# A hybrid decoder step on eight cores: attention's transfers spread over its units, unit 0's scores moved ahead of the last gate-branch tile

## Chip, cores and metric

The kernel runs on all 8 cores of one Trainium2 chip. Each core computes 256 positions of the prompt and one of eight sample sequences; no data passes between cores, and the program is the same on all of them. The time is the device time of the slowest core, in microseconds. A verdict compares medians of runs.

## What is computed

One layer of a decoder with two head groups, then a gated feed-forward stage:

```python
h = rmsnorm(x, g_mix)
z = h @ w_in                       # recurrence input xa, gate branch ga, q, k, v (512 columns each)
ya = rg_lru(causal_dwconv(xa, 4)) * gelu(ga)
yb = attention(rope(q), rope(k), v)        # 8 heads of 64, three dilated windows:
                                           # (128, 1), (512, 4), (2048, 16), weighted by their denominators
x = x + concat[ya, yb] @ w_out
h = rmsnorm(x, g_ffn)
x = x + (gelu(causal_dwconv(h @ w_ffn_gate, 3)) * (h @ w_ffn_up)) @ w_ffn_down
y = rmsnorm(x, g_final)
```

The prompt has 2048 positions, D_MODEL is 1024, D_FF is 3072, all in fp32. The sample has 4 new positions for each of 8 sequences with a cache of 2048 keys and values. New keys, values and states are outputs too.

## The kernel before, in words

Each engine has a program of its own, written out by hand in one function per engine, and semaphores alone order them. There is no planner: the order of lines in a function is the order on that engine. All ordinary transfers are issued by SyncE (the first function), in the order of its lines; an issue that has to wait for a semaphore holds up every later one.

Products are computed in three fp32r matmuls, from a high and a low part of both operands (`product`, L1383 to L1385). A weight tile of 128 x 1024 is therefore loaded (`load_s`, into one of RAW = 4 buffers `w_raw`), split by ScalarE (high part, `split_s`, L521) and VectorE (low part, L874), and used by 24 matmuls (`stream_tile`). A load into a buffer waits until the low part of the tile four before it is made. The tiles are numbered: 0 to 3 queries, 4 to 7 the gate branch, 8 to 15 the out projection (AT_OUT = 8), 16 to 63 gate and up of the feed-forward stage (AT_GU = 16), then down.

The stages on a core: seven chunks of 256 past positions, then its own chunk with the sample (c = LAST); tiles 0 to 7; attention; out; feed-forward. The change lies at the end of tiles 4 to 7 and in attention.

Attention has TILES = 10 units: eight alike (UNITS, each 32 query positions of all heads, 640 keys, in two halves), then the halo (three positions before the core's own) and the sample. For unit u:

- TensorE: `scores(u)` (L1478, halo and sample L1501), into PSUM banks that the unit before used, so it waits for that unit's masking; `turn(u)` transposes the weights (L1559); `weigh(u)` multiplies with the values (L1585, halo and sample L1593) and counts `valued`; `turn_back(u)` (L1604).
- VectorE: `mask(u, half)` adds the mask to the scores (L1112, counts `masked`), then copies and scales.
- ScalarE: `probs(u, half)` takes exponentials (L705), then copies. Gelu and exponential are in different tables, and a table load (ACT_TABLE_LOAD) stands ahead of a function that the loaded table lacks.
- GpSimd: `roll_mask(u)` writes the unit's mask from a table (L1312 to L1316).
- SyncE: `load_values(u)` loads the unit's values in four DMAs of scattered rows (L399 to L402), into one of three buffers, once `weigh(u - 3)` is done.

On TensorE the loop does scores(i + 1), turn_back(i - 2), weigh(i - 1), turn(i). Ahead of it come the four gate-branch tiles and then scores(0). `turn(0)` waits until all four gelus of the gate branch have read their banks. `queries(m)` on VectorE rotates half the queries after `take_pair` on ScalarE; scores(0) needs both, and all keys.

Before, SyncE issues around attention: keys; values of unit 2; tiles 8 to 11; both masks; values of units 3 to 7, with the key stores (`o["k"]`, `o["k_smp"]`) behind unit 6's; x (`x1`, for the residual) when `ya` is done; then the LRU state and tiles 12 onward. The outputs `conv_a`, `lru_h`, `k`, `k_smp` count on `stored`, 16 each.

Of the kernel before, what the change touches and what calls it, by code (L numbers as in the profile page):

```python
# [36 lines left out]
JT = D_LRU // P  # L37
# [24 lines left out]
NEAR = P  # L62
# [29 lines left out]
def build(nc, a, o):  # L92
    with ExitStack() as ctx:
# [246 lines left out]
        def _(e):  # L340
# [16 lines left out]
            def load_s(n):  # L357
                if n >= RAW:
                    e.wait_ge(s_lo_done, n - RAW + 1)
                e.dma_start(w_raw[n % RAW][:], a["w"][n]).then_inc(s_loaded[n % RAW], 16)  # L360
# [80 lines left out]

            e.wait_ge(roped, 2 * NC + 2)
            load_values(2)
            for n in range(AT_OUT, AT_OUT + RAW):
                load_s(n)
            e.wait_ge(gx_done, NC)
            e.wait_ge(i_done, NC)
            e.dma_start(msk_halo[:], a["mask_halo"]).then_inc(msk_loaded[0], 16)
            e.dma_start(msk_smp[:], a["mask_smp"]).then_inc(msk_loaded[1], 16)
            for u in range(3, UNITS):  # L450
                load_values(u)
                if u == 6:
                    e.dma_start(o["k"], kd[:, :, NEAR:]).then_inc(stored, 16)
                    e.dma_start(o["k_smp"], ks_new[:]).then_inc(stored, 16)
            e.wait_ge(ya_done, 3)
            e.dma_start(x1[:], a["x_own"]).then_inc(x1_loaded, 16)
            e.dma_start(o["lru_h"], h_out[:]).then_inc(stored, 16)
            for n in range(AT_OUT + RAW, STREAM):
                load_s(n)
            e.wait_ge(f_saved, 2 * FT)  # L460
            e.dma_start(o["conv_f"], f_out[:]).then_inc(stored, 16)
# [10 lines left out]
        def _(e):  # L472
# [220 lines left out]
            split_s(5)  # L693
            split_s(6)
            take_pair(2 * NC + 1, W, (s_done, 4), -SCALE)
            for j in range(JT):
                e.wait_ge(s_done, JT + j + 1)
                e.activation(gl[:, j], ps[:, 4 + j, 0:W], ACT.Gelu_apprx_tanh).then_inc(gelu_done, 1)
                if j == 0:
                    split_s(7)  # L700

            def probs(u, half):
                e.wait_ge(masked, sets(u - 1) + half + 1)
# [24 lines left out]
            for i in range(-1, TILES + 2):  # L728
                if 0 <= i - 2 < TILES:
                    take_yb(i - 2)  # L730
                if i + 1 < TILES:
                    probs(i + 1, 0)
                if 0 <= i < TILES:
                    take_near(i)
                if i + 1 < UNITS:
                    probs(i + 1, 1)
                if i == 5:
                    e.wait_ge(ya_done, 3)
                    e.activation(y_hi[:, 0:JT], ya[:], ACT.Copy).then_inc(yhi_done, 1)
                if i == UNITS + 1:  # L740
                    e.wait_ge(yb_done, UNITS)
                    e.activation(y_hi[:, JT:, OWN], yb[:, :, OWN], ACT.Copy).then_inc(yhi_done, 1)
                if i in EARLY_SPLITS:
                    split_s(AT_OUT + EARLY_SPLITS.index(i))
# [20 lines left out]
                e.activation(uc[f % 2][:], uc[f % 2][:], ACT.Gelu_apprx_tanh).then_inc(gelu2, 1)  # L765

            def split_ff(f):
                e.wait_ge(ff_done, f + 1)
                e.activation(ff_hi[:, f], ffr[f % 2][:], ACT.Copy).then_inc(ffhi_done, 1)

# [44 lines left out]
        def _(e):  # L815
# [278 lines left out]
            split_s(5)  # L1094
            queries(0)
            split_s(6)
            split_s(7)
            queries(1)

            def mask(u, half):  # L1100
                e.wait_ge(scored, u + 1)
# [83 lines left out]

            def after_out(d):
                e.wait_ge(s_done, AT_OUT + d + 1)
                e.wait_ge(x1_loaded, 16)
                e.tensor_tensor(x1[:, d], ps[:, d % 4, 0:W], x1[:, d], ALU.add).then_inc(x1_done, 1)

            def split_h2(d):
# [41 lines left out]
                e.tensor_tensor(ffr[f % 2][:], uc[f % 2][:], ps[:, 2 + f % 2, 0:W], ALU.mult).then_inc(ff_done, 1)  # L1233

            def split_ff(f):
                e.wait_ge(ffhi_done, f + 1)
                e.tensor_tensor(ff_lo[:, f], ffr[f % 2][:], ff_hi[:, f].bitcast(F32), ALU.subtract).then_inc(fflo_done, 1)

# [32 lines left out]
        def _(e):  # L1271
# [61 lines left out]
            e.wait_ge(gx_done, NC)  # L1333
            e.wait_ge(i_done, NC)
            e.wait_ge(mtab_loaded, 16)
            for u in range(UNITS):
                roll_mask(u)

# [42 lines left out]
        def _(e):  # L1381
# [78 lines left out]
            def scores(u):  # L1460
# [8 lines left out]
                def middle(rows, j, g):  # L1469
                    return kf2[rows, :, j, 32 * g:32 * g + 32]  # L1470
# [1 line left out]
                def far(rows, j, g, a_):  # L1472
                    return kf3[rows, :, j].rearrange("p c (a b n) -> p a b c n", a=STEP2, b=STEP2)[:, 2 * a_:2 * a_ + 2, g]

                def both_halves(out, at_, n, j, keys_):
                    for half in range(2):
                        rows = slice(HD * half, HD * half + HD)
                        last = e.matmul(unit_banks(u, half)[32 * j:32 * j + 32, at_:at_ + n], qb[rows, j, u], keys_(rows), start=True, stop=True)  # L1478
                    return last

                lo = first_col(u)
                if u < UNITS:
                    for j in range(JT):
                        both_halves(None, lo, DENSE, j, lambda rows: kd[rows, j])
                    for j in range(JT):
                        both_halves(None, 512, N2, j, lambda rows: middle(rows, j, u // 2))
                    for j in range(JT):
                        last = both_halves(None, 512 + N2, 2 * N3, j, lambda rows: far(rows, j, u // 2, u % 2))
                else:
                    out, every = unit_banks(u, 0), slice(0, P)  # L1490
                    if u == HALO_T:
# [51 lines left out]
                stream_tile(n, ps[:, n, 0:W], h_hi[c % 2], h_lo[c % 2], True, True)  # L1543
            for j in range(JT):
                e.wait_ge(raw_out, 2 * LAST + 1 + j // 2)
                stream_tile(JT + j, ps[:, 4 + j, 0:W], h_hi[c % 2], h_lo[c % 2], True, True)
            scores(0)

            def turn(u):
                if u == 0:  # L1550
# [265 lines left out]
```

## Time and profile before

| what | us |
| --- | --- |
| median of 3 runs (lowest, highest) | 653.28 (651.3, 654.15) |
| the profiled execution | 653.19 |
| its span, first to last instruction, slowest core (7) | 651.4 |
| spans of the eight cores | 641.3 to 651.4 |
| TensorE busy in the span | 619.5 |
| VectorE, ScalarE, GpSimd busy | 464.2, 368.3, 118.1 |

The rows below are of the slowest core unless they say otherwise. A timeline row is: start, duration (of the whole merged group), engine, line, operation, output <- inputs, shape, count, and in brackets the idle time of the engine just before and what ended it. "issue" there means that the profile shows nothing that the engine waited for. PE is TensorE (PEld its weight loads), DVE VectorE, ACT ScalarE, POOL GpSimd, SPq the issues of SyncE.

### The profile page before, as it was taken

What the parts mean: (1) busy time and instruction counts of PE and PEld (TensorE: products, weight loads), DVE (VectorE), ACT (ScalarE), POOL (GpSimd) and SP (SyncE); (2) the same over time, 40 slices, a digit from 0 to 9 for tenths busy, and PEclk for the clock granted to TensorE, in tenths of its full rate; (3) what the DMA queues carried; (4) which work ended last, traced back from release to release, by engine and by line L of the source; (5) the groups of instructions that cost most, each with busy time, mean ns of one, the idle gap of its engine ahead of it and who ended that gap; (6) DMA issues with size and microseconds to landing.
All of it is one profiled execution on the core that took longest, in us unless ns stands there. A gap on an engine that the chain in (4) does not pass through costs nothing.

```text
span 651.4 us, 13576 instructions; the slowest of 8 cores (641.3 to 651.4 us)
## 1 busy us (share of the span) xinstructions
PE 619.5 (95%) x5593; PEld 584.7 (90%) x5593; DVE 464.2 (71%) x730; ACT 368.3 (57%) x626; POOL 118.1 (18%) x179
## 2 busy tenths in 40 slices
PE   3999999999999999999998879999999999999994
PEld 2989999898999989896996657999999999999994
DVE  4886996969597787966587663777777777764432
ACT  5678565556756547373855473665555555554430
POOL 0071010101010010100111100233433344301121
PEclk9999999999999999999999898899999999999997
DMA  8913202121210202039785581456666565656501
GB/s 238 308 32 131 80 1 85 61 83 64 82 65 29 85 37 82 1 111 284 243 278 160 151 231 36 146 164 203 183 178 181 177 187 176 184 192 190 177 32 66
DMA packets 32982, 87.87 MB, mean 135 GB/s; under 512 B 6292, under 2 KB 10772, under 8 KB 31896
## 3 DMA queue, kind: packets, MB, share of 16 engines
q1 hardware_dynamic: 32488, 86.47, 42.6%
q8 instruction: 44, 0.72, 0.5%
q10 hardware_dynamic: 432, 0.54, 0.4%
q14 instruction: 18, 0.15, 0.1%
HBM read 77.45 MB, written 9.54 MB: 134 GB/s over the span
## 4 chain that ended last, share of the span: by engine, by line
PE 90%; DMA 4%; issue 2%; ACT 1%; DVE 1%; SPq 0%; POOLq 0%; POOL 0%; DVEq 0%
PE ps L1383 28%; PE ps L1385 27%; PE ps L1384 27%; DMA w_raw<-in_w 2%; PE ps L1585 2%; PE ps L1478 2%; PE ps L1559 2%; DMA xh<-in_x_past 1%; PE ps L1501 1%; DVE wv_lo L870 1%; PE ps L1593 1%; PE ps L1394 0%; PE ps L1604 0%; ACT sq_first L627 0%; ACT xc L578 0%
## 5 line engine op out<-in xcount | busy, mean ns | idle before, releaser
L1383 PE MATMUL ps<-h_hi,w_hi 128*128 128x256 f32 (+1 forms) x512 | 146.5, 286 | 11.3 <-DVE w_lo L1026 11.3
L1383 PE MATMUL ps<-h_hi,s_hi 128*128 128x262 f32 x512 | 147.3, 288 | 0.0
L1385 PE MATMUL ps<-h_hi,s_lo 128*128 128x262 f32 x512 | 146.2, 286 | 0.0
L1384 PE MATMUL ps<-h_lo,s_hi 128*128 128x262 f32 x512 | 146.0, 285 | 0.0
L1385 PE MATMUL ps<-h_hi,w_lo 128*128 128x256 f32 (+1 forms) x512 | 145.9, 285 | 0.0
L1384 PE MATMUL ps<-h_lo,w_hi 128*128 128x256 f32 (+1 forms) x512 | 145.5, 284 | 0.0
L874 DVE TENSOR_TENSOR s_lo<-w_raw,s_hi 128x1024 fp32r<-128x1024 f32 x88 | 108.0, 1231 | 27.6 <-ACT s_hi L521 27.6
L521 ACT ACTIVATE s_hi<-w_raw 128x1024 fp32r<-128x1024 f32 x88 | 92.2, 1052 | 37.9 <-PE ps L1385 37.9
L1383 PEld LDWEIGHTS ps<-h_hi,w_hi 128*128 128x128 f32 x512 | 98.5, 192 | 11.6 <-DVE w_lo L1026 11.6
L1384 PEld LDWEIGHTS ps<-h_lo,w_hi 128*128 128x128 f32 x512 | 98.9, 193 | 0.0
L1385 PEld LDWEIGHTS ps<-h_hi,w_lo 128*128 128x128 f32 x512 | 98.2, 192 | 0.0
L1384 PEld LDWEIGHTS ps<-h_lo,s_hi 128*128 128x128 f32 x512 | 97.8, 191 | 0.0
L1383 PEld LDWEIGHTS ps<-h_hi,s_hi 128*128 128x128 f32 x512 | 97.4, 190 | 0.2 <-issue 0.2
L1385 PEld LDWEIGHTS ps<-h_hi,s_lo 128*128 128x128 f32 x512 | 97.4, 190 | 0.0
L1371 POOL TENSOR_TENSOR uc<-uc,rstd 128x262 f32<-128x262 f32 x24 | 41.9, 1745 | 86.1 <-ACT uc L765 86.1
L1383 PE MATMUL ps<-wv_hi,h_hi 128*128 128x512 f32 (+1 forms) x136 | 54.5, 400 | 0.2 <-DVE wv_lo L870 0.2
L1383 PE MATMUL ps<-ff_hi,s_hi 128*128 128x262 f32 x192 | 54.6, 285 | 0.0
L1385 PE MATMUL ps<-ff_hi,s_lo 128*128 128x262 f32 x192 | 54.6, 284 | 0.0
L1384 PE MATMUL ps<-ff_lo,s_hi 128*128 128x262 f32 x192 | 54.6, 284 | 0.0
L1384 PE MATMUL ps<-wv_lo,h_hi 128*128 128x512 f32 (+1 forms) x136 | 53.6, 394 | 0.0
L1385 PE MATMUL ps<-wv_hi,h_lo 128*128 128x512 f32 (+1 forms) x136 | 53.6, 394 | 0.0
L1329 POOL TENSOR_SCALAR r_<-r_ 128x1024 f32<-128x1024 f32 (+1 forms) x8 | 8.4, 1053 | 177.8 <-DVE t_ L892 177.8
(225 smaller groups left out, 1143.2 us busy)
## 6 DMA issues: line engine op xcount, KB each, us to landing
w_raw<-in_w SPq DMA_DIRECT2D x99, 512.0 KB, 4.6
xh<-in_x_past SPq DMA_DIRECT2D x6, 1024.0 KB, 4.9
keys_of_window<-rot SPq DMA_DIRECT2D x7, 512.0 KB, 2.7
values_of_window<-vst SPq DMA_DIRECT2D x14, 256.0 KB, 3.1
kf<-keys_of_window SPq DMA_DIRECT2D x5, 512.0 KB, 8.0
rope<-in_rope_past SPq DMA_DIRECT2D x7, 256.0 KB, 3.5
ks<-in_cache_k SPq DMA_DIRECT2D x4, 448.0 KB, 6.9
va<-values_of_window SPq DMA_DIRECT2D x8, 192.0 KB, 5.0
```

Of the source, the lines that this page charges most:

```text
L521: e.activation(s_hi[slot(n)][:], w_raw[n % RAW][:], ACT.Copy).then_inc(s_hi_done, 1)
L870: e.tensor_tensor(lo[:, :, at_], w_raw0[t % RAW0][:], hi[:, :, at_].bitcast(F32), ALU.subtract).then_inc(w0_lo, 1)
L874: e.tensor_tensor(s_lo[slot(n)][:], w_raw[n % RAW][:], s_hi[slot(n)][:].bitcast(F32), ALU.subtract).then_inc(s_lo_done, 1)
L1329: e.tensor_scalar(r_[:, :, 0:n], r_[:, :, 0:n], -1.0, 1.0, ALU.mult, ALU.add).then_inc(a_done, 1)
L1371: e.tensor_tensor(uc[f % 2][:], uc[f % 2][:], rstd2[:], ALU.mult).then_inc(ucr, 1)
L1383: e.matmul(out, st_hi, mv_hi, start=first, stop=False)
L1384: e.matmul(out, st_hi, mv_lo, start=False, stop=False)
L1385: return e.matmul(out, st_lo, mv_hi, start=False, stop=last)
L1478: last = e.matmul(unit_banks(u, half)[32 * j:32 * j + 32, at_:at_ + n], qb[rows, j, u], keys_(rows), start=True, stop=True)
L1501: last = e.matmul(out[32 * j:32 * j + 32, at_:at_ + n], qz[:, j, u - UNITS], keys_(j), start=True, stop=True)
L1559: ins = e.transpose(to, pm[u % 2][half][:, P * i:P * i + P], ident[:])
L1585: last = e.matmul(ps[32 * j:32 * j + 32, 6, HD * half:HD * half + HD], pt[u % 2][:, P * to + 32 * j:P * to + 32 * j + 32], v[:, P * j + HD ...
```

## The change

SyncE issues tile 8 after unit 2's values, then tiles 9 and 10 behind the values of units 3 and 4, the masks behind those of units 5 and 6, tile 11 behind unit 7's. x goes in four DMAs of a quarter: two when `ya` is done, then, when unit 6 is weighed, tile 12 and the other two. When unit 7 is weighed come tiles 13 to 15, then the LRU state and the key stores, then tiles 16 onward. The masks no longer wait for the gates of the recurrence.

TensorE does scores(0) ahead of gate-branch tile 3 of 0 to 3. ScalarE does the first three gelus, unit 0's exponentials, the last gelu; tile 7 is split ahead of the gelus. VectorE does queries(1) ahead of tile 7's split. GpSimd's mask copies wait for six tile splits. ScalarE and VectorE wait for four stores ahead of the first feed-forward split, since the stored keys lie where its product goes. `both_halves` loses an unused argument.

```diff
@@ SyncE
             load_values(2)
-            for n in range(AT_OUT, AT_OUT + RAW):
-                load_s(n)
-            e.wait_ge(gx_done, NC)
-            e.wait_ge(i_done, NC)
-            e.dma_start(msk_halo[:], a["mask_halo"]).then_inc(msk_loaded[0], 16)
-            e.dma_start(msk_smp[:], a["mask_smp"]).then_inc(msk_loaded[1], 16)
+            load_s(AT_OUT)
             for u in range(3, UNITS):
                 load_values(u)
+                if u in (3, 4):
+                    load_s(AT_OUT + u - 2)
+                if u == 5:
+                    e.dma_start(msk_halo[:], a["mask_halo"]).then_inc(msk_loaded[0], 16)
                 if u == 6:
-                    e.dma_start(o["k"], kd[:, :, NEAR:]).then_inc(stored, 16)
-                    e.dma_start(o["k_smp"], ks_new[:]).then_inc(stored, 16)
+                    e.dma_start(msk_smp[:], a["mask_smp"]).then_inc(msk_loaded[1], 16)
+                if u == 7:
+                    load_s(AT_OUT + 3)
             e.wait_ge(ya_done, 3)
-            e.dma_start(x1[:], a["x_own"]).then_inc(x1_loaded, 16)
+            for i in range(4):
+                if i == 2:
+                    e.wait_ge(valued, UNITS - 1)
+                    load_s(AT_OUT + RAW)
+                e.dma_start(x1[:, 2 * i:2 * i + 2], a["x_own"][:, 2 * i:2 * i + 2]).then_inc(x1_loaded, 16)
+            e.wait_ge(valued, UNITS)
+            for n in range(AT_OUT + RAW + 1, AT_GU):
+                load_s(n)
             e.dma_start(o["lru_h"], h_out[:]).then_inc(stored, 16)
-            for n in range(AT_OUT + RAW, STREAM):
+            e.dma_start(o["k"], kd[:, :, NEAR:]).then_inc(stored, 16)
+            e.dma_start(o["k_smp"], ks_new[:]).then_inc(stored, 16)
+            for n in range(AT_GU, STREAM):
                 load_s(n)
@@ ScalarE
-            for j in range(JT):
+            split_s(7)
+
+            def gate_branch(j):
                 e.wait_ge(s_done, JT + j + 1)
                 e.activation(gl[:, j], ps[:, 4 + j, 0:W], ACT.Gelu_apprx_tanh).then_inc(gelu_done, 1)
-                if j == 0:
-                    split_s(7)
+
+            for j in range(JT - 1):
+                gate_branch(j)
...
                 if i + 1 < UNITS:
                     probs(i + 1, 1)
+                if i == -1:
+                    gate_branch(JT - 1)
...
             def split_ff(f):
+                if f == 0:
+                    e.wait_ge(stored, 16 * 4)
@@ VectorE
             split_s(6)
+            queries(1)
             split_s(7)
-            queries(1)
...
-                e.wait_ge(x1_loaded, 16)
+                e.wait_ge(x1_loaded, 64)
...
             def split_ff(f):
+                if f == 0:
+                    e.wait_ge(stored, 16 * 4)
@@ GpSimd
             e.wait_ge(mtab_loaded, 16)
+            e.wait_ge(s_lo_done, 6)
             for u in range(UNITS):
                 roll_mask(u)
@@ TensorE
                 e.wait_ge(raw_out, 2 * LAST + 1 + j // 2)
+                if j == JT - 1:
+                    scores(0)
                 stream_tile(JT + j, ps[:, 4 + j, 0:W], h_hi[c % 2], h_lo[c % 2], True, True)
-            scores(0)
```

## Rows read from the trace of the kernel before

**Rows 1.** The page: busy time, and the queues with packets, MB, share.

```profile
PE 619.5 (95%) x5593; PEld 584.7 (90%) x5593; DVE 464.2 (71%) x730; ACT 368.3 (57%) x626; POOL 118.1 (18%) x179
...
q8 instruction: 44, 0.72, 0.5%
```

**Rows 2.** Span and mean granted clock of the cores.

```profile
core 2: 641.3 us, clock 0.996
...
core 7: 651.4 us, clock 0.984
```

**Rows 3.** Timeline of TensorE in attention, from unit 3's scores to the sample's.

```profile
356.71 0.51 PE L1478 MATMUL ps<-kd,qb 64*32 64x384 f32 x1
360.63 0.65 PE L1478 MATMUL ps<-kd,qb 64*32 64x384 f32 x8 [3.41 <-issue]
...
366.37 0.88 PE L1478 MATMUL ps<-kd,qb 64*32 64x384 f32 x16
...
370.47 0.88 PE L1478 MATMUL ps<-kd,qb 64*32 64x384 f32 x16
...
379.15 0.88 PE L1478 MATMUL ps<-kd,qb 64*32 64x384 f32 x16
...
381.84 0.25 PE L1585 MATMUL ps<-va,pt 128*32 128x64 f32 x3 [0.45 <-issue]
...
383.99 0.43 PE L1501 MATMUL ps<-kd,qz 128*32 128x128 f32 x8
...
389.54 0.32 PE L1585 MATMUL ps<-vd,pt 128*32 128x64 f32 x1 [3.53 <-issue]
...
393.71 2.37 PE L1501 MATMUL ps<-ks,qz 128*32 128x512 f32 x16
```

**Rows 4.** TensorE's waits: us in total, times, longest.

```profile
PE ps L1478 <- DVE st L1112: 2.1, 2, 1.7
```

**Rows 5.** Windows: length, busy us of PE, PEld, DVE, ACT, POOL, granted clock, DMA share, GB/s.

```profile
352.00:360.60 8.60, 4.80 (x144) 3.34 (x142) 6.71 (x18) 5.07 (x12) 1.43 (x4) 1.00 1.02 348
...
381.84:389.50 7.66, 4.17 (x126) 3.37 (x126) 3.73 (x10) 4.75 (x10) 0.00 (x0) 0.92 0.98 312
389.54:395.00 5.46, 5.46 (x76) 4.07 (x80) 1.47 (x4) 0.87 (x2) 0.00 (x0) 0.50 0.09 32
361.00:364.00 3.00, 3.00 (x84) 2.08 (x72) 1.18 (x3) 0.70 (x2) 0.00 (x0) 0.50 0.50 131
366.40:374.60 8.20, 8.02 (x276) 6.08 (x276) 7.71 (x21) 6.36 (x15) 1.16 (x3) 1.00 0.48 128
376.50:381.40 4.90, 4.89 (x167) 3.64 (x167) 4.54 (x10) 4.55 (x10) 0.00 (x0) 1.00 0.76 196
```

**Rows 6.** Timeline of SyncE's issues in attention.

```profile
348.30 2.38 SPq L360 DMA_DIRECT2D w_raw<-in_w  x4
```

**Rows 7.** TensorE's waits on core 2.

```profile
PE ps L1478 <- issue: 2.0, 1, 2.0
```

**Rows 8.** Timeline of ScalarE around the last gelu.

```profile
346.80 0.39 ACT L698 ACTIVATE gl<-ps 128x262 f32<-128x262 f32 x1 [2.53 <-PE ps L1385]
347.21 1.28 ACT L705 ACT_TABLE_LOAD   x1
349.02 0.83 ACT L705 ACTIVATE pm<-pm,st 128x640 f32<-128x640 f32 x1 [0.53 <-DVE st L1112]
```

**Rows 9.** Timeline of VectorE: a split beside GpSimd's copies, and the head.

```profile
326.21 1.52 DVE L874 TENSOR_TENSOR s_lo<-w_raw,s_hi 128x1024 fp32r<-128x1024 f32 x1
...
338.01 1.22 DVE L874 TENSOR_TENSOR s_lo<-w_raw,s_hi 128x1024 fp32r<-128x1024 f32 x1
...
342.63 0.75 DVE L956 STREAM_SHUFFLE sh<-raw 128x524 f32<-128x524 f32 x1
...
345.35 1.16 DVE L1007 TENSOR_TENSOR qb<-raw,sh 128x256 f32<-128x256 f32 x2
...
348.15 0.82 DVE L1112 CUSTOM_DVE_ANT_0 pm<-ps,msk 128x640 f32<-128x640 f32 x1 [1.64 <-PE ps L1478]
```

More of the change, by code:

```diff
@@ L1473, in far, with both_halves @@
                     return kf3[rows, :, j].rearrange("p c (a b n) -> p a b c n", a=STEP2, b=STEP2)[:, 2 * a_:2 * a_ + 2, g]
-                def both_halves(out, at_, n, j, keys_):
+                def both_halves(at_, n, j, keys_):
                     for half in range(2):
@@ L1483, in scores @@
                     for j in range(JT):
-                        both_halves(None, lo, DENSE, j, lambda rows: kd[rows, j])
+                        both_halves(lo, DENSE, j, lambda rows: kd[rows, j])
                     for j in range(JT):
-                        both_halves(None, 512, N2, j, lambda rows: middle(rows, j, u // 2))
+                        both_halves(512, N2, j, lambda rows: middle(rows, j, u // 2))
                     for j in range(JT):
-                        last = both_halves(None, 512 + N2, 2 * N3, j, lambda rows: far(rows, j, u // 2, u % 2))
+                        last = both_halves(512 + N2, 2 * N3, j, lambda rows: far(rows, j, u // 2, u % 2))
                 else:
```

## The prediction

> **What bounds it.** I read the page first: TensorE is busy 619.5 us of a span of 651.4 [rows 1], so a gain has to come from time in which TensorE stands still or runs slowly. The spans of the cores come second: 651.4 us on the slowest, 641.3 on the fastest, at granted clocks of 0.984 and 0.996 [rows 2]. The program is the same on every core, so 10 us of the slowest core's time is no work at all. The third view is TensorE in order of time in attention [rows 3]. Among its eight alike units the clean period is 4.10 us, 366.37 to 370.47, from one unit's scores to the next. The other stretches are longer:
>
> - Unit 3 starts its scores at 356.71, then TensorE stops 3.41 us for "issue", which is nothing that the profile shows, and unit 4 begins at 366.37: 9.66 us for 4.10, so 5.56 lost.
> - Units 5 and 6 together take 8.68 (370.47 to 379.15) for 8.20: 0.48 lost.
> - Unit 7 takes 4.84, with a stop of 0.45: 0.74 lost.
> - From the halo's scores at 383.99 to the sample's at 393.71 is 9.72, with a stop of 3.53. The stretch has a little less work than a unit, so 5.62 lost.
>
> The two long stops cost 2 us more than they last because the clock falls behind them: it reads 0.50 from 361 to 364 and from 389.54 to 395 [rows 5]. 1.3 us of the sample's scores lie in that too: another 0.65.
>
> Behind the stops are thus 5.56 + 0.48 + 0.74 + 5.62 + 0.65 = 13.05 us. Beside them, the head: the scores of units 1 and 2 wait for the masking of the unit before, 2.1 us in two waits, the longer 1.7 [rows 4].
>
> **What the stops are.** They come in the middle of runs of matmuls that wait for no semaphore. From the third to the fourth, 381.84 to 389.5, the window counts 126 matmuls and 126 weight loads [rows 5], 252 instructions. The instruction queue moved 44 packets for 5593 matmuls and as many loads [rows 1], 254 instructions a packet. So I read a stop as the place where one packet of TensorE's program ends and the next has not come. A unit uses up a bit over one packet in 4.10 us. In the other stages a packet lasts longer (11186 instructions in 651 us are 15 us a packet on average), so a full queue costs nothing there.
>
> The late packets meet a full data queue. In 352 to 360.6 the DMA share is 1.02 at 348 GB/s, in 381.84 to 389.5 it is 0.98 at 312; with 0.48 the period is clean, with 0.76 a packet is a little late [rows 5]. SyncE filled it: four weight tiles at 348.30 [rows 6] with both masks behind them, and ahead of the second long stop, in the order of the code, the key store, unit 7's values, all of x and two tiles. By their shapes a tile (128 x 1024 fp32) is 0.52 MB, the masks 0.33 and 0.46, x 1.07, the key store 0.52, one unit's values (256 rows of 512) 0.52.
>
> **The change, part by part.** *Transfers.* All bytes stay. Of the four tiles at 348.30 one stays ahead of unit 3, one each goes behind the values of units 3, 4 and 7. The masks go behind the values of units 5 and 6. x goes in two halves, the first behind unit 7's tile, the second behind the tile that waits for unit 6's weighing. The key store goes into the out projection. The queue then gets, with each unit's values, 1.05 MB (units 3 and 4), 0.85, 0.98, then 1.57 (values, tile, half of x), then 1.05 (tile, half of x), then two tiles.
>
> How late a packet is at each load: at values alone nothing (128 GB/s in 366.4 to 374.6). At 196 GB/s over 4.9 us, 0.96 MB, unit 7 lost 0.74. At 2.4 and 3.0 MB (312 and 348 GB/s over 7.66 and 8.6 us) the loss was 5.6 [rows 3, 5]. For the five groups near 1 MB I take 0.4 each, between the 0 of the clean unit and unit 7's 0.74, since a packet is not always asked for when the queue is fullest: 2.0 (0 to 3.7). For the 1.57 MB the nearest row is unit 7's again, by bytes 1.2; its ends are 0 and the second stop's 5.62. The last two tiles come beside the halo and the sample, where the loss had ended after 393.71: 0. Sum 3.2, between 0 and 9.3. I expect no fall of the clock: core 2's stop at unit 3 lasted 2.0 us [rows 7], and its mean clock is 0.996 [rows 2].
>
> The moved loads are in time: the tiles for out are issued two units or more before their splits, the masks about four units before they are used, x only after the sample. The key store then lies beside out's matmuls, where a packet lasts long; without that cover its 0.52 MB would cost what unit 7 lost, 0.74, once. ScalarE's and VectorE's new wait for four stores stands ahead of the first gated product; behind it is everything of the feed-forward stage, but the stores go out during out's first tiles, two stages of tiles earlier. Nothing.
>
> *Head.* The scores of unit 0 move ahead of the last gate tile. A gate tile takes 2.92 us (one gelu's wait for it, 2.53, and the gelu, 0.39 [rows 8]). In it VectorE can mask unit 0, two passes from 348.15 at 0.82 [rows 9], so the wait of 1.7 goes. For that the second query rotation must be done when the third gate tile ends, 343.8 (one tile ahead of the last gelu's 346.80). Before, it ran from 342.63 to 346.5; now it follows the split of 338.01 at once, from 339.2 to 343.1 [rows 9]. But GpSimd's mask copies, which now wait for six splits, fall beside the query rotations. Beside them a split took 1.52 us instead of 1.22 [rows 9]; three to four such operations would cost 1.0, so TensorE waits 0 to 0.4 there.
>
> ScalarE pays: gelu, exponential, gelu, exponential need two more table loads of 1.28 [rows 8]. Behind the last gelu unit 1's exponentials are queued, and unit 0's transposes wait for it. In the times of before: the last tile runs 345.1 to 348.05, unit 1's scores to 349.4. VectorE masks unit 0 from 345.2, ScalarE follows with two exponentials of 0.83 [rows 8] and ends them at 347.8, loads to 349.1, does the gelu to 349.5, loads to 350.8. The transposes want the gelu at 349.4: 0.1. They end at 350.7, but unit 1 is masked at 351.0: 0.3. So of 2.1 some 1.5 is gained. Ends: 2.1 with no new wait, and minus 0.5 if both loads (2.56) fell on TensorE.
>
> **Sum.** The profiled execution took 653.2 us, its span 651.4 and 1.8 around it; the median of the runs is 653.3. 653.2 - 1.5 - 13.05 + 3.2 = 641.85, so 641.9.
>
> **Rivals.**
>
> - *No packet is late any more.* 653.2 - 1.5 - 13.05 = 638.6. For it: at a share of 0.76 the loss was only 0.74. Against: 0.48 went in units 5 and 6 at hardly more than values. 0.12.
> - *One long stop stays.* The 1.57 MB group does what the second stop does now, 5.6 with its slow clock instead of 1.2: 646.3, and 648.0 with 0.74 at the other five. For it: tile and half of x are issued right behind the values. Against: that stop had 2.4 MB. 0.17.
> - *The stops are not the data queue's.* If a packet is asked for many units ahead, what fills the queue while a unit runs cannot hold TensorE up, and the stops have another cause, tied to these places in the program. Then they stay and only the head gains: 651.7, no change by measurement. For it: the profile names no releaser. Against: the loss follows the share in four places. 0.05.
> - *Slower: the queue no longer drains.* Values and a tile are 1.05 MB in 4.10 us, 256 GB/s, and the full queue moved 312 to 348 [rows 5]. If values, which are scattered rows, use more of it than their bytes say (128 GB/s at 0.48 would be 267 at 1.0), it stays full from unit 3 on. Each of seven packets is then late as the two are now, 7 x 5.6 = 39.2, and the time is 677.9. It decides at 14.55 / 7 = 2.1 us a unit. Against: unit 7 carried 0.96 MB and lost 0.74. 0.04.
>
> The third has a rule behind it. The Trainium skill, "Runtime: NRT & Kernel Launch", section "Instruction fetch mechanics", gives TensorE room for 2048 instructions, refilled in blocks of 256. The packets agree with the blocks (254 instructions by the count above). With the room, an estimate from that page is eight blocks in hand, and the result would be the third rival's.
>
> **Numbers.** The forecast has 0.60 (its own range 639.5 to 645), what is left 0.02. From 637.8 to 648 lie the forecast, most of the first rival and of the second. 0.5% is 3.3 us, about what a measurement can tell from no change. Faster than 650.0 are the forecast and the first two rivals, 0.89; within, the third and a rest, 0.06; slower, the fourth and a rest, 0.05.
>
> **What would show it.** Right: TensorE's stops for "issue" in attention fall from 7.4 us to 2 to 4 in all, none over 2.5; the clock reads 1.00 through all units; periods are 4.1 to 4.9, the longest behind unit 7's values; unit 1's scores follow the last gate tile with no wait; two more table loads of 1.28. Wrong: a stop of 3 us or a clock of 0.50 between the units; stops at the same places with an idle queue; TensorE waiting over 0.5 for the queries or for the last gelu; a wait for a weight tile in out.

## The result and the profile after

The changed kernel takes 648.6 us (median), 653.7 before it on the same chip: a ratio of 0.9915, 95% interval 0.9895 to 0.9935. It is faster by 5 us (0.85%; the interval leaves out 1) where 11 were forecast, and lies 0.6 us above the range. The profiled execution took 648.74. In some executions, one of seven here (657.86 us), the cores of one die ran longer at a lower granted clock: medians in this document count them, ratios, intervals and spans do not.

The first view is the page with its busy times and the instruction queue: the work is the same [rows 1], so what was gained is idle time.

```profile
PE 615.1 (95%) x5593; PEld 581.1 (90%) x5593; DVE 463.3 (72%) x730; ACT 370.9 (57%) x628; POOL 116.5 (18%) x179
...
q8 instruction: 44, 0.72, 0.5%
```

Span and clock of the cores, to be set against [rows 2]:

```profile
core 4: 646.9 us, clock 0.991
...
core 6: 640.4 us, clock 0.991
...
die 0 (median of its cores): 641.6 us, clock 0.993
die 1 (median of its cores): 641.7 us, clock 0.992
```

The slowest core is 5 us above the median of its own die and of the other. TensorE's timeline on that core, from the head to the sample's scores, answers to [rows 3]:

```profile
347.71 0.88 PE L1497 MATMUL ps<-kd,qb 64*32 64x384 f32 x16
...
350.80 0.88 PE L1497 MATMUL ps<-kd,qb 64*32 64x384 f32 x16 [0.42 <-DVE st L1128]
...
354.64 0.88 PE L1497 MATMUL ps<-kd,qb 64*32 64x384 f32 x16
...
359.79 0.21 PE L1605 MATMUL ps<-vb,pt 128*32 128x64 f32 x1 [2.22 <-issue]
...
361.18 0.88 PE L1497 MATMUL ps<-kd,qb 64*32 64x384 f32 x16
...
365.28 0.88 PE L1497 MATMUL ps<-kd,qb 64*32 64x384 f32 x16
...
370.00 0.36 PE L1605 MATMUL ps<-vd,pt 128*32 128x64 f32 x10 [2.13 <-issue]
...
371.81 0.88 PE L1497 MATMUL ps<-kd,qb 64*32 64x384 f32 x16
...
376.07 0.88 PE L1497 MATMUL ps<-kd,qb 64*32 64x384 f32 x16
...
379.26 0.25 PE L1605 MATMUL ps<-va,pt 128*32 128x64 f32 x3 [0.94 <-issue]
...
381.41 0.42 PE L1520 MATMUL ps<-kd,qz 128*32 128x128 f32 x8
...
386.14 0.22 PE L1605 MATMUL ps<-vd,pt 128*32 128x64 f32 x1 [2.70 <-issue]
...
387.67 2.37 PE L1579 MATMUL ps<-ident,pm 128*128 128x128 f32 x10
...
389.96 1.71 PE L1520 MATMUL ps<-ks,qz 128*32 128x512 f32 x16
```

The two long stops of before are four of 0.94 to 2.70 us, and a wait of 0.42 is left of the head's 2.1 [rows 4]. The periods from unit 3 on are 6.54, 4.10, 6.53, 4.26, 5.34, and 8.55 for the halo. Behind the last stop the transposes take 2.37 us for the 1.31 of a clean unit: the clock fell behind it to 0.50, 1.2 of 2.4 GHz (window below).

The waits of the same core, in all and the longest:

```profile
PE ps L1605 <- issue: 8.0, 4, 2.7
...
PE ps L1497 <- DVE st L1128: 0.4, 1, 0.4
```

Windows (busy us of each engine, clock, DMA share, GB/s) over unit 3's period, unit 7's, the last stop and what follows it, to be set against [rows 5]:

```profile
354.64:361.18 6.54, 4.32 (x141) 3.14 (x140) 4.08 (x11) 3.00 (x9) 0.97 (x4) 1.00 0.56 169
376.07:381.41 5.34, 4.40 (x140) 3.27 (x140) 3.66 (x8) 3.85 (x10) 0.00 (x0) 1.00 0.88 240
...
384.00:386.00 2.00, 0.00 (x0) 0.00 (x0) 0.17 (x2) 0.92 (x2) 0.00 (x0) 1.00 0.00 0
387.00:389.60 2.60, 2.60 (x34) 2.43 (x27) 0.29 (x1) 0.35 (x2) 0.00 (x0) 0.50 0.31 66
```

Two things stand in them. Unit 3 lost 2.44 us at 169 GB/s, less than the 196 at which unit 7 of before lost 0.74 [rows 5]: the mean load of a period does not tell how late a packet is. And TensorE stood still until 386.14 while the data queue had moved nothing since 384.

The packets of the instruction queue (q8) are dated in the same trace, and they say what TensorE waited for. From 379.26, where it went on behind the stop before, to 383.68 no packet of q8 moved, but 478 of data did, 1.13 MB. From 383.68 to the end of the stop at 386.14 one packet of q8 moved, and hardly any data:

```profile
q1 hardware_dynamic: 478, 1.13, 77.9%
```

```profile
q8 instruction: 1, 0.02, 2.5%
q1 hardware_dynamic: 3, 0.00, 0.3%
```

That packet moved from 383.69 to 384.69, and TensorE went on 1.45 us later. It is the same everywhere: in all the traces of this document 304 stops for "issue" between unit 0's scores and the out projection last over 0.3 us, and each ends 1.1 to 1.7 us behind the end of a packet of q8. From the end of the third stop on this core to the end of the fourth TensorE goes through 126 matmuls and 126 weight loads, and twice that between the ends of the stops ahead of them, so one packet or two. The stops are late packets of the program, then. What is late is the start of the transfer, here 4.4 us behind the moment when TensorE began the packet before; the transfer itself takes about 1 us (a median of 0.96 to 1.09 in each run).

SyncE's issues show what lies ahead of a packet in unit 3: behind unit 0's weighing (unit 3's values go into unit 0's buffer) the values and tile 9 go out in 2.2 us, 1.05 MB at once.

```profile
353.53 0.30 SPq L399 DMA_DIRECT2D va<-values_of_window  x1
...
355.28 0.43 SPq L360 DMA_DIRECT2D w_raw<-in_w  x1
...
377.02 1.27 SPq L360 DMA_DIRECT2D w_raw<-in_w  x1
378.33 0.91 SPq L460 DMA_DIRECT2D x<-in_x_own  x2
```

The head on ScalarE, to be set against [rows 8]: exponentials of unit 0, table load, last gelu, table load, unit 1's exponential.

```profile
347.30 1.28 ACT L709 ACT_TABLE_LOAD   x1
348.59 0.39 ACT L709 ACTIVATE gl<-ps 128x262 f32<-128x262 f32 x1
349.00 1.28 ACT L717 ACT_TABLE_LOAD   x1
350.29 0.83 ACT L717 ACTIVATE pm<-pm,st 128x640 f32<-128x640 f32 x1
```

### The profile page after: what moved, and what is told of

It reads as the page before. It is cut to its first block, busy times and chain, and to the rows that moved or that the text cites. A ratio compares the mean times of both kernels' runs of the same rounds, so it can differ in the third digit from the quotient of the medians.

```text
span 646.9 us, 13584 instructions; the slowest of 8 cores (640.4 to 646.9 us)
## 1 busy us (share of the span) xinstructions
PE 615.1 (95%) x5593; PEld 581.1 (90%) x5593; DVE 463.3 (72%) x730; ACT 370.9 (57%) x628; POOL 116.5 (18%) x179
## 4 chain that ended last, share of the span: by engine, by line
PE 91%; DMA 4%; issue 2%; ACT 1%; DVE 1%; SPq 0%; POOLq 0%; POOL 0%; DVEq 0%
PE ps L1402 28%; PE ps L1404 28%; PE ps L1403 28%; DMA w_raw<-in_w 2%; PE ps L1605 2%; PE ps L1497 2%; PE ps L1579 2%; DMA xh<-in_x_past 1%; DVE wv_lo L886 1%; PE ps L1613 1%; PE ps L1413 0%; PE ps L1520 0%; PE ps L1624 0%; ACT sq_first L636 0%; ACT xc L587 0%
```

## The experiments

One measure serves all runs: the **lost time** of a core, from unit 3's scores to the sample's, less 24.48 us (five clean periods of 4.10 and the halo's 3.98). On the core above it is 35.32 - 24.48 = 10.84; on the slowest core before, 12.5. "Mean core" and "slowest" are spans, averaged over the executions of a kernel. Lost time is from the profiled execution, mean of its eight cores and the largest. Each ratio is to the kernel before, run beside it on the same chip.

| kernel | median us | ratio, interval | mean core, slowest | lost: mean, largest |
| --- | --- | --- | --- | --- |
| before | 653.7 | 1 | 646.6, 651.4 | 10.1, 12.5 |
| changed | 648.6 | 0.9915, 0.9895 to 0.9935 | 642.5, 646.1 | 7.2, 10.8 |
| head alone | 650.85 | 0.9962, 0.9944 to 0.9979 | 644.2, 649.1 | 9.8, 15.6 |
| transfers alone | 648.89 | 0.9938, 0.9917 to 0.9959 | 643.8, 647.2 | 6.4, 7.7 |
| groups half a unit later | 648.21 | 0.9916, 0.9901 to 0.9932 | 643.0, 646.4 | 9.3, 12.8 |
| tiles 9, 10 taken out | 646.87 | 0.9895, 0.9863 to 0.9928 | 641.3, 644.8 | 5.8, 7.4 |
| late groups thinned | 642.3 | 0.9827, 0.9784 to 0.9870 | 639.1, 640.4 | 4.8, 6.2 |
| both | 641.75 | 0.9828, 0.9788 to 0.9867 | 637.9, 640.6 | 3.7, 5.2 |
| values alone | 640.26 | 0.9799, 0.9770 to 0.9828 | 636.4, 638.3 | 1.4, 2.4 |

### The two halves of the change

The head alone: the new order on all engines, SyncE's lines as before.

```diff
@@ SyncE, against the changed kernel
-            load_s(AT_OUT)
+            for n in range(AT_OUT, AT_OUT + RAW):
+                load_s(n)
...
-            for i in range(4):
...
+            e.dma_start(x1[:], a["x_own"]).then_inc(x1_loaded, 16)
...
```

> The order of transfers of the kernel before, with the new order of the four other engines. Both theories have the head worth 1.5 us or a little more and the stops left as they were: ratio 0.9975 (0.996 to 0.999), two stops of 2 to 4 us per core, at unit 3 and in unit 7's weighing. If the head were worth nothing or cost something (table loads), 1.000 or above; if the new order of transfers alone made the stops of the changed kernel worse than forecast, this run says nothing of it.

The mean core gained 2.4 us and the time 2.5 (1.4 to 3.7). The stops stay: on one core that of the halo lasts 5.44 us.

The transfers alone: the new SyncE lines, the other engines as before.

```diff
@@ TensorE, against the changed kernel
-                if j == JT - 1:
-                    scores(0)
                 stream_tile(JT + j, ps[:, 4 + j, 0:W], h_hi[c % 2], h_lo[c % 2], True, True)
+            scores(0)
...
```

> The change's transfers without its new head (unit 0's scores behind the last gate tile, its exponentials behind the last gelu, as before). If the two parts add, it lies about 1.6 us over the changed kernel, some 650.2, since the head alone was worth a ratio of 0.9962 (2.5 us) or, by TensorE's rows, 1.67 us. Rival: the transfers alone give nothing, the head gives all, and what the stops lose is only moved: then 652 to 654.

The ratio is 0.9938, 4.1 us, with an interval that overlaps the changed kernel's; by the ratios it lies 1.5 us above it, near the 1.6 expected. On the mean core the halves gain 2.4 and 2.8, together 4.1. Within the intervals they add up, and neither is nothing.

### Is it the queued data?

First all value loads of units 3 to 7 are left out (these units use the values of units 0 to 2, so the output differs), and the rest of the transfers stays where the change has it.

```diff
             for u in range(3, UNITS):
-                load_values(u)
+                e.wait_ge(valued, u - 2)
                 if u in (3, 4):
...
```

> The changed kernel without the value loads of units 3 to 7, which compute with the values of units 0 to 2; tiles, masks and x stay where they are. Theory Q and M both: groups of 0.52 MB or less, so no stop over 0.3 at units 3 to 6, one of up to 1 behind unit 7 (1.05 MB). If the stops had another cause than the data queue, they would stay at 1 to 2.5 us at the same places.

One execution took 640.54 us. The lost time falls from a mean of 7.2 to 2.3; what is left is a stop of 1.1 to 1.5 us in unit 3 on every core, where none over 0.3 was expected, and under 0.8 elsewhere.

Then everything else goes too: tiles 8 to 11 and both masks ahead of unit 3, x behind unit 6's weighing.

```diff
+            for n in range(AT_OUT, AT_OUT + 3):
+                load_s(n)
             e.wait_ge(roped, 2 * NC + 2)
             load_values(2)
-            load_s(AT_OUT)
+            load_s(AT_OUT + 3)
+            e.dma_start(msk_halo[:], a["mask_halo"]).then_inc(msk_loaded[0], 16)
+            e.dma_start(msk_smp[:], a["mask_smp"]).then_inc(msk_loaded[1], 16)
             for u in range(3, UNITS):
-                load_values(u)
...
+                e.wait_ge(valued, u - 2)
...
```

> Leaves out the value loads of units 3 to 7 (these units use the values of units 0 to 2), so the output differs. The masks and the tiles 8 to 11 lie ahead of unit 3, the rest of x behind unit 6's weighing: from unit 1 to unit 6 nothing is loaded. Theory, a packet of TensorE's program is late only by the data queued ahead of it: no stop over 0.3 us in units 3 to 6, the stop of 1.1 to 1.5 us in unit 3 that was left without value loads is gone too, about 637 to 639. Rival, the stop in unit 3 belongs to TensorE's own order (short matmuls use up two packets faster than a packet can come, whatever is queued): it stays at 1.0 to 1.5 us on all cores.

639.5 us. Behind unit 3 no core stops at all (0.02 us lost on the mean): every stop of units 4 to 7 and the halo belongs to the data. In unit 3 a stop of 0.4 to 1.1 stays, on the rival's side, though it had 1.0 to 1.5. Here it is on core 1, with the window ahead of it: the queue had been as good as idle for 5 us.

```profile
358.26 0.22 PE L1599 MATMUL ps<-vb,pt 128*32 128x64 f32 x1 [1.12 <-issue]
```

```profile
350.00:352.00 2.00, 2.00 (x108) 1.42 (x97) 2.00 (x4) 1.81 (x6) 0.54 (x2) 1.00 0.79 302
352.00:357.10 5.10, 5.10 (x174) 3.75 (x163) 4.67 (x14) 3.23 (x8) 0.72 (x2) 1.00 0.03 11
```

The packets say what this stop is. In this kernel each packet of units 1 to 7 starts to move 0.64 to 1.60 us after TensorE has begun the one before it, which is therefore taken as the moment when it is asked for. Ahead of the stop TensorE was through its packet in 2.9 us, against 3.9 for one of units 4 to 6:

```profile
354.22:357.14 2.92, 2.92 (x127) 2.21 (x127) 2.92 (x9) 1.48 (x4) 0.00 (x0) 1.00 0.02 6
```

The next one moved from 355.83 to 356.73 and ran from 358.26. On all eight cores that packet lasts 2.91 us, and the next starts 0.93 to 1.60 us behind its beginning, moves for 0.9 to 1.3 and runs 1.3 to 1.5 later, 3.3 to 4.0 in all. So this stop needs no queued data: TensorE is through a packet before the next can be there.

A last run takes tile 11 and the masks out of that queue as well.

```diff
@@ against the run before
-            load_s(AT_OUT + 3)
-            e.dma_start(msk_halo[:], a["mask_halo"]).then_inc(msk_loaded[0], 16)
-            e.dma_start(msk_smp[:], a["mask_smp"]).then_inc(msk_loaded[1], 16)
             for u in range(3, UNITS):
                 e.wait_ge(valued, u - 2)
+                if u == 6:
+                    e.dma_start(msk_halo[:], a["mask_halo"]).then_inc(msk_loaded[0], 16)
+                    e.dma_start(msk_smp[:], a["mask_smp"]).then_inc(msk_loaded[1], 16)
...
-            for n in range(AT_OUT + RAW, AT_GU):
+            for n in range(AT_OUT + RAW - 1, AT_GU):
```

> The run with nothing loaded from unit 3 to unit 7, its value loads left out, with tile 11 (0.52 MB) and both masks taken also out of the queue ahead of unit 2. Theory, the stop of 0.4 to 1.1 us that was left in unit 3 comes from packets asked for while that queue was still full, ahead of unit 2: it falls from a mean of 0.7 us to under 0.45, as in the runs that had one tile fewer there. Rival, TensorE uses up its two packets faster than one can come in units 0 to 3: the mean stays at 0.7 us.

The stop stays at a mean of 0.7 us: that expectation missed, and the rival's came. In the five runs with one group below, where tile 10 (and in four of them tile 9) is gone from there too, it has a mean of 0.4 to 0.5 (single cores 0 to 1.1). So what is queued in the head may have a part in its length; why that packet starts sooner on some cores than on others stays open.

### Which groups cost

Tiles 9 and 10 loaded ahead of unit 1, the rest as in the change:

```diff
+            for n in range(AT_OUT, AT_OUT + 3):
+                load_s(n)
             e.wait_ge(roped, 2 * NC + 2)
             load_values(2)
-            load_s(AT_OUT)
             for u in range(3, UNITS):
                 load_values(u)
-                if u in (3, 4):
-                    load_s(AT_OUT + u - 2)
```

> The changed kernel with only the tiles 9 and 10 taken out of units 3 and 4 and loaded ahead of unit 1, so that the groups of units 3 and 4 hold 0.53 MB each in place of 1.05. Theory, the lateness grows with what is queued when the packet is asked for: the first two stops fall from about 2.2 to about 1.2 and below 1 us, 2 to 4 us in all, 645 to 647; the stops in units 6 and 7 stay. Rival, a stop taken away comes back at the next packet: 648 to 649.

The complement: tiles 9 and 10 stay, the late groups are thinned.

```diff
             load_s(AT_OUT)
+            e.dma_start(msk_halo[:], a["mask_halo"]).then_inc(msk_loaded[0], 16)
             for u in range(3, UNITS):
...
                 if u == 5:
-                    e.dma_start(msk_halo[:], a["mask_halo"]).then_inc(msk_loaded[0], 16)
-                if u == 6:
                     e.dma_start(msk_smp[:], a["mask_smp"]).then_inc(msk_loaded[1], 16)
-                if u == 7:
-                    load_s(AT_OUT + 3)
-            e.wait_ge(ya_done, 3)
-            for i in range(4):
-                if i == 2:
-                    e.wait_ge(valued, UNITS - 1)
-                    load_s(AT_OUT + RAW)
+                if u >= 6:
+                    e.wait_ge(ya_done, 3)
+                    q = slice(2 * u - 12, 2 * u - 10)
+                    e.dma_start(x1[:, q], a["x_own"][:, q]).then_inc(x1_loaded, 16)
+            e.wait_ge(valued, UNITS - 1)
+            for i in range(2, 4):
...
             e.wait_ge(valued, UNITS)
-            for n in range(AT_OUT + RAW + 1, AT_GU):
+            for n in range(AT_OUT + RAW - 1, AT_GU):
```

> The complement: tiles 9 and 10 stay in units 3 and 4, and tile 11, the halo mask, the second half of x and tile 12 leave the groups of units 5 to 7. Theory: the stops in units 3 and 4 stay at about 2 us each, those from unit 6 on fall to under 1.5 in all, 644 to 646; with the run in which units 3 and 4 were lightened the gains should add up to the 6.9 us of the run that did both. Rival, stops only move: no gain over the changed kernel beyond 1 us.

And both together (tile 11 then lies behind unit 2's values, with the halo mask):

```diff
+            for n in range(AT_OUT, AT_OUT + 3):
+                load_s(n)
...
-            load_s(AT_OUT)
+            load_s(AT_OUT + 3)
+            e.dma_start(msk_halo[:], a["mask_halo"]).then_inc(msk_loaded[0], 16)
...
```

> The changed kernel with tiles 8 to 11 and the halo's mask ahead of unit 3 (three of the tiles behind the keys, ahead of the wait for the queries), values alone with units 3 and 4, the sample's mask with unit 5, a quarter of x with units 6 and 7 each, the rest of x when unit 6 is weighed, tiles 12 to 14 when unit 7 is. Theory Q: the queue is empty when the packets of units 3 and 4 are asked for, so no stop there; up to 0.5 at units 5 to 7, 1 behind unit 6's weighing: 640 to 643 us, ratio 0.982. Theory M: five groups of 0.5 to 1 MB, the same 641 to 642. Against both, if 2.9 MB ahead of unit 3 hold up its packet as before: a stop of 2 to 3.4 at unit 3, ratio 0.99.

Against the changed kernel the first gains 0.2%, which is within the intervals, and the second 0.9%, the two together 0.9%. On the lost time of the mean core it is 1.3, 2.4 and 3.5 us of 7.2, which adds up. So the late groups (mask, tile, x) cost more than tiles 9 and 10, and the time hardly shows the latter once the former are gone. That second expectation, 644 to 646, was too cautious, and the 6.9 us do not split evenly. The third time, 641.75, is what both its theories had, so it does not tell them apart.

### When a group is issued

SyncE waits for transposes ahead of each unit's values, so that the groups start about half a unit later.

```diff
             for u in range(3, UNITS):
+                e.wait_ge(turned, sets(u - 2))
                 load_values(u)
```

> The changed kernel; SyncE waits before each unit's group of transfers (values with tile or mask) for one more event, the end of unit u - 2's transposes, so the same bytes start 1.2 to 1.3 us later in each unit. Theory Q (a program packet waits for what is queued when it is asked for): the packet asked for at the start of unit 3's scores now goes ahead of the group, the stops at units 3 to 6 fall below 0.5 us each, the one behind unit 7 stays: 3 to 5 us less than the changed kernel, ratio to before about 0.985. Theory M (lateness goes by the bytes per unit, as the prediction had it): the bytes are the same, so the stops stay: ratio 0.9915.

The loss in unit 3 fell from a mean of 1.8 to 0.7, and behind unit 3 it rose from 5.3 to 8.6; one stop lasts 4.90 us. The time is the same, 0.9916, as theory M had it; the 3 to 5 us of theory Q did not come. Only the places speak against M: the same bytes, issued later, cost 1.1 us less in unit 3 and 3.2 more behind it. That a price hangs on what a packet meets when it is asked for is shown by the runs with one group, next.

### What one group costs

In a kernel with nothing loaded from unit 3 to unit 7 (the value loads left out), one group is issued behind unit 2's weighing and no longer ahead of unit 2: tiles 10 and 11, or 9 to 11.

```diff
             for u in range(3, UNITS):
                 e.wait_ge(valued, u - 2)
+                if u == 5:
+                    for n in range(AT_OUT + 1, AT_OUT + RAW):
+                        load_s(n)
...
```

> The same with two tiles (10 and 11, 1.05 MB) in the group and tile 9 ahead of unit 1. The prediction priced a group near 1 MB at 0.4 us. Theory: 1 to 2 us lost in units 4 to 6. Rival, the price holds: 0.2 to 0.6 us.

> The kernel without value loads in units 3 to 7 and with nothing loaded there, except one group of three tiles (9 to 11, 1.57 MB) issued at once when unit 2's weighing is done. It leaves out the value loads of units 3 to 7. The prediction priced the group of that size at 1.2 us. Theory, a packet asked for behind the whole group comes 2 us late or more and the clock adds to it: units 4 to 6 lose 2 to 4 us on most cores against the run with nothing loaded. Rival, the price holds: 0.8 to 1.5 us.

> A second look at the kernel with the group of three tiles behind unit 2's weighing (value loads of units 3 to 7 left out), to see how far one look repeats: a mean loss of 1.6 to 2.4 us in units 4 to 6 if it does, with one core in eight or none over 4 us.

Lost behind unit 3, on the mean of eight cores: 0.64 us with 1.05 MB (0.0 to 1.7), 2.11 with 1.57 MB (0.5 to 5.0), and 2.21 when run again (0.8 to 4.9). In units 4 to 6 alone, of which the expectations speak, it is 0.52 (the rival's 0.2 to 0.6 came), 1.94 (between the two) and 2.11 (as expected). The prices of the prediction, 0.4 and 1.2, were too low by 1.6 and 1.8 times by the loss behind unit 3. Four groups of 0.53 MB behind unit 3 (the kernel with values alone, below) lose 0.14 together. The price grows much faster than the bytes.

The packets show how. With three tiles, on every core and both times, one packet is asked for 3.3 to 3.8 us behind the first issue of the group. It starts to move 2.2 to 5.0 us later, about when the second of the three tiles lands (5.3 to 8.1 us behind the first issue); with two tiles the packet asked for at that place waits 0.8 to 2.9. The core that lost 0.5 had its third tile 7.0 us behind the first issue, the one that lost 5.0 at 9.7.

The worst of these cores: the issue, the stop, and a window in the stop.

```profile
361.63 2.50 SPq L360 DMA_DIRECT2D w_raw<-in_w  x3
```

```profile
372.35 0.54 PE L1601 MATMUL ps<-vd,pt 128*32 128x64 f32 x24 [3.25 <-issue]
```

```profile
370.10:372.30 2.20, 0.00 (x0) 0.00 (x0) 0.27 (x2) 0.48 (x2) 0.00 (x0) 1.00 0.02 9
```

Here too TensorE stands still for 2.2 us behind a queue that is already empty: its packet moved from 369.97 to 370.92 and ran from 372.35.

The group of three tiles issued behind transposes: of unit 3 (below), or of unit 4 (`u == 5`, `sets(4)`).

```diff
                 if u == 4:
+                    e.wait_ge(turned, sets(3))
                     for n in range(AT_OUT + 1, AT_OUT + RAW):
                         load_s(n)
```

> The group of three tiles (1.57 MB) with nothing else loaded in units 3 to 7, whose value loads are left out, issued behind unit 3's transposes, half a unit ahead of the run that issued it behind unit 2's weighing and a whole unit ahead of the run in which ScalarE waited for the first of the tiles. ScalarE has some 2 us more in hand for that tile than there. Theory, the loss depends on what is queued in the moment a packet is asked for: the mean loss over the cores differs from the 2.0 us of the earlier look by 0.7 us or more, and the stops sit at another place. Rival, size alone sets it: 1.6 to 2.4 us.

> The group of three tiles (1.57 MB), issued some 2 us later, behind unit 4's transposes in place of unit 2's weighing; value loads of units 3 to 7 left out as there. Theory, what counts is how much is queued in the moment a packet is asked for: the same bytes cost another amount, by 1 us or more, than in the run with the earlier group, and at another place. Rival, a group costs by its size alone: the same loss within 0.5 us.

The first of these expectations has the order wrong. TensorE does unit 3's transposes behind unit 2's weighing, not ahead of it: on the mean of the cores the group went out 9.1 us behind unit 3's scores, and 7.9 in the run without this wait. 1.2 us later it costs 2.94 on the mean, 0.7 to 0.8 more. The theory had 0.7 or more, but the cores of one run lie between 0.5 and 5.0, so that difference is not shown; and the stops sit mostly at the same place, in unit 6, where it had them elsewhere. The same packet is asked for 2.1 us behind the first issue on six cores, and waits 3.1 to 4.6.

The second run, whose group went out 5.3 us later, tells nothing of packets. ScalarE's next instruction was the split of tile 9, which had not landed, and everything behind it on ScalarE waited, then TensorE for ScalarE:

```profile
371.95 1.06 ACT L527 ACTIVATE s_hi<-w_raw 128x1024 fp32r<-128x1024 f32 x1 [4.27 <-DMA w_raw<-in_w]
```

```profile
373.33 2.39 PE L1576 MATMUL ps<-ident,pm 128*128 128x128 f32 x10 [4.07 <-ACT yb L731]
```

### Values alone

From unit 3 to unit 7 only the values are loaded, x behind unit 6's weighing, tiles 12 to 15 behind unit 7's.

```diff
@@ against the kernel with nothing loaded from unit 3 to unit 7
             for u in range(3, UNITS):
-                e.wait_ge(valued, u - 2)
+                load_values(u)
             e.wait_ge(ya_done, 3)
             e.wait_ge(valued, UNITS - 1)
             for i in range(4):
                 e.dma_start(x1[:, 2 * i:2 * i + 2], a["x_own"][:, 2 * i:2 * i + 2]).then_inc(x1_loaded, 16)
             e.wait_ge(valued, UNITS)
             for n in range(AT_OUT + RAW, AT_GU):
                 load_s(n)
```

> The changed kernel with nothing but each unit's values, 0.53 MB, loaded from unit 3 to unit 7: tiles 8 to 11 and both masks lie ahead of unit 3, x behind unit 6's weighing, the next tiles behind unit 7's. Theory, a group of 0.53 MB delays a packet by little: a stop of about 1.1 us in unit 3 as in the two runs with groups of that size, none over 0.8 us behind it, 640 to 641.5, 7 to 8 us under the changed kernel. Rival, x and the tiles, now later, are waited for at the output projection: 642 or more, and TensorE waits for a load behind the sample unit.

640.26 us, ratio 0.9799 (0.9770 to 0.9828): it beats both kernels. TensorE on core 4:

```profile
356.60 0.22 PE L1599 MATMUL ps<-vb,pt 128*32 128x64 f32 x1 [0.82 <-issue]
...
357.99 0.88 PE L1491 MATMUL ps<-kd,qb 64*32 64x384 f32 x16
...
362.10 0.88 PE L1491 MATMUL ps<-kd,qb 64*32 64x384 f32 x16
...
366.20 0.88 PE L1491 MATMUL ps<-kd,qb 64*32 64x384 f32 x16
...
370.30 0.88 PE L1491 MATMUL ps<-kd,qb 64*32 64x384 f32 x16
...
374.40 0.42 PE L1514 MATMUL ps<-kd,qz 128*32 128x128 f32 x8
```

Four periods of 4.10 in a row, and one short stop. TensorE waits for no load behind the sample, so the rival fell. On core 0 it waits 1.81 us for keys ahead of unit 0's scores, a wait that the kernel before does not have.

## Why the prediction was off, step by step

- **The reading of the stops** was right: every one over 0.3 us ends 1.1 to 1.7 us behind a packet of q8, and with nothing loaded all stops behind unit 3 go. The third rival, stops that are not the data queue's, fell with that. In all the traces a packet starts to move 0.3 to 7.2 us after TensorE has begun the one before, never ahead of that (971 packets, taken between 348.5 and 380 us of every core), and TensorE stops at the end of that one if the next has not come: there is one packet in hand. The Trainium skill, "Runtime: NRT & Kernel Launch", section "Instruction fetch mechanics", also says that the instruction memory is only two lines, 32 KiB in lines of 16 KiB, with purely sequential prefetch; in its sentence on sizes 32 KiB is that of most engines, and TensorE has 128 KiB. The runs go with two blocks for TensorE too, and not with eight: eight are by estimate 23 us of work or more (8 x 2.91), while a group issued from 361.63 on stopped TensorE at 369.10.
- **The head, -1.5,** was right: of 2.1 us of waits 0.42 is left, 1.7 gained, with two table loads of 1.28 and no wait for queries or gelu. By the time alone it is 2.5 (1.4 to 3.7).
- **The old stops, -13.05,** go only in part. The one in unit 3's scores is gone (a new one comes behind them), but those of 0.45 and 3.53 [rows 3] stand at the same matmuls as the new ones of 0.94 and 2.70. Those two are what the forecast has in its new term, for the last two groups.
- **"How late a packet is at each load", +3.2, is the step that failed.** On the profiled slowest core it was 10.84. 653.2 - 1.7 - 13.05 + 10.84 = 649.3, near the 648.74 measured. Its premise, that a packet is late by the mean load of a period, did not hold: the packet waits for what lies queued when it is asked for. Three things were too small in it:
  1. The price of a group. It was scaled from the mean load of unit 7's period. By the runs with one group it is 0.64 for 1.05 MB and about 2.15 for 1.57 MB, so 5 x 0.64 + 2.15 = 5.35 in place of 3.2.
  2. The stop in unit 3 that stays with no transfer beside it, 1.1 us lost on the mean, had no term. With it the sum is 6.45; the mean of the eight cores is 7.17, and 0.7 stays unexplained.
  3. The slowest of eight. The sum took a price for a mean core, but the time is that of the core with the worst of it: 3.6 us above the mean core over the executions of the changed kernel (642.5 and 646.1). It was core 4, 3, 4, 6, 5 and 1 in six of them, so no core is slow by itself. Of the 10.84, then, 3.2 was forecast, about 2.15 is the price, 1.1 the stop in unit 3, 0.7 unexplained and 3.6 the slowest core.
- **No fall of the clock** was wrong: behind the stop of 2.70 us the granted clock was 0.50, and that stop of 2.70 cost 4.57. Behind those of 2.22 and 2.13 on that core it was 1.00.
- **The rivals.** The second, one long stop at 5.6 behind the 1.57 MB, had the place right and the size high: the units with that group and the halo lost 3.9 on the mean core and 5.8 on the slowest (1.24 and 4.57). That its times, 646.3 and 648.0, come near the 648.6 measured is in part luck: it has neither the stop in unit 3 that needs no data nor the spread of the cores. The first, no packet late, is what values alone come near to (640.26 against 638.6). The fourth, a queue that never drains, did not come: the share reads 0.00 between groups.
- **What would show it**: stops of 2 to 4 us in all and none over 2.5 (8.0 and 2.70), periods up to 4.9 (8.55), a clock of 1.00 (0.50 once). That the longest period lies behind unit 7's values is right.

## What to carry to other kernels

Where an engine runs many short instructions, its program is itself a transfer; keep bulk loads out of that stage, or in groups of one small transfer at a time, and load them in a stage of long instructions: 0.53 MB a unit cost next to nothing here, 1.05 MB 0.6 us, 1.57 two. In a profile the sign is idle time put to "issue" in the middle of matmuls, with a packet of the instruction queue that ends 1 to 2 us ahead of its end. Price a late packet by what is queued in the moment it is asked for, not by the mean load. Where eight cores run the same program and the time is the slowest's, add the spread between the cores to any cost that depends on chance.

## What the runs showed of the hardware beside that

- A late packet runs 1.1 to 1.7 us after it has moved, so TensorE stays stopped behind a data queue that is empty: 2.1 us from 384.0 to 386.14 in the changed kernel, 2.2 in the run with one group. What a packet waits on before it moves, beside that data are queued then, the traces do not say.
- With nothing loaded, the late packet of unit 3 needed 3.3 to 4.0 us from the moment when it was asked for until it ran. That stop came 5 us behind the last heavy load (share 0.03 from 352.0 to 357.1), because the packet before it, 256 instructions, was done in 2.91.
- The switch from exponential to gelu cost little beside its load of 1.28 us, 1.31 in all: exponentials end at 347.28, the gelu starts at 348.59.
